# Bias of the gated units by a small matmul instead of a broadcast, and a first stage whose own rows stay unsplit

### What does this kernel compute?

```python
def rmsnorm(x, g):
    y = x * lax.rsqrt(jnp.mean(x * x, axis=-1, keepdims=True) + EPS)
    return y * g

for layer in range(2):                    # D = 1024, FFN_HIDDEN = 2816
    hn = rmsnorm(x, norm_mix_g[layer])
    if layer == 0:
        proj = hn @ a_w_in + a_b_in       # 1024 -> q, fz, i, g (1024 each), xq (512)
        m_out = hgrn2_mixer(proj[..., :-512], lb_all[0], a_onorm_g)
    else:
        proj = hn @ b_w_in + b_b_in       # 1024 -> a, gate (1024 each), xq (512)
        a, gate = jnp.split(proj[..., :-512], 2, axis=-1)
        u = a * jax.nn.sigmoid(gate)      # the gated units
        m_out = silu(layernorm(causal_conv31(u) + b_dw_b))
    kv = rmsnorm(mem, mem_norm_g) @ xattn_w_kv[layer]
    x_out = cross_attn(proj[..., -512:], kv[..., :512], kv[..., 512:])
    x = x + jnp.concatenate([m_out, x_out], axis=-1) @ w_out[layer]
    gu = rmsnorm(x, norm_ffn_g[layer]) @ ffn_w_gu[layer]
    x = x + (silu(gu[..., :2816]) * gu[..., 2816:]) @ ffn_w_down[layer]
return rmsnorm(x, final_norm_g)
```

### What was edited?

The bias of the gated units is no longer broadcast to 128 rows by DMA. Its 8 KB are loaded as four rows, split into a rounded row and the rest, and `unit_bias` puts them into PSUM by one single-pass matmul of 36 partitions (rows 0 to 3 the rounded part, 32 to 35 the rest, zeros between) ahead of each unit's product. For that x is scaled by row before it is turned, so that the product comes out scaled; the sigmoid reads PSUM directly and `unit_rows` is gone. The bank is then held until `unit` has read it. The final gain is loaded as 4 KB and spread over the partitions by eight small matmuls and two ScalarE copies. The first stage multiplies the own tile unsplit (`own_rows`), runs filler matmuls around its first turning, and orders the prior tiles' products by operand (`prior_rows`). Two splits, one load and one turning change places, and the filler ahead of the layer norm is two matmuls of 256 columns, not three of 512.

```diff
 WHOLE = [FIRST["conv"]] + list(range(FIRST["conv"] + 3, FIRST["xq1"] + 2)) + [FIRST["out1"], FIRST["out1"] + 1, FIRST["gu1"] + 1, FIRST["down1"] + 3]
 SPLIT = [n for n in range(NCH) if n not in WHOLE]
+SPLIT.insert(SPLIT.index(FIRST["conv"] + 1), SPLIT.pop(SPLIT.index(FIRST["vals1b"])))
 PLACE = {n: i for i, n in enumerate(SPLIT)}
...
-FETCHES.insert(FIRST["conv"] + 2, FETCHES.pop(FIRST["vals1b"]))
+FETCHES.insert(FIRST["conv"], FETCHES.pop(FIRST["vals1b"]))
...
-KEEP_UP = 3
+WARM_UP = 11
+KEEP_WARM = 7
+KEEP_UP = 2
...
+        bias_raw = place("bias_raw", [4, BLK], at=at_bias)
+        bias_sel = place("bias_sel", [36, 4, P], F32R, at=at_bias + 2048)
+        bias_pair = place("bias_pair", [36, BLK], F32R, at=at_bias + 4096)
+        bias_zero = place("bias_zero", [36, BLK], at=at_bias + 6144)
+        hn0 = place("hn0", [P, KT, P], at=at_f)
+        fin_parts = place("fin_parts", [KT, P], at=at_hn + 20 * KB)
...
-            return xs[:, :] if u == MAIN else source(u)
+            return xs[:, :] if u in (MAIN, MIX1) else source(u)
...
-                    sp.wait_ge(c_glu, 4)
+                    sp.wait_ge(chunk_done, FIRST["conv3"] + 2)
...
+                    sp.dma_start(bias_rows[:, :], rows_in[0:1, 0:2 * D].partition_broadcast(P)[:, 0, :]).then_inc(in_rows, 16)
                     sp.dma_start(mrow[:, :, :], mem.rearrange("t p d -> p t d")).then_inc(in_mem, 16)
-                    sp.dma_start(bias_rows[:, :], rows_in[0:1, 0:2 * D].partition_broadcast(P)[:, 0, :]).then_inc(in_rows, 16)
-                if n == FIRST["gu0"] + 4:
+                if n == FIRST["gu0"] + 8:
 
                     sp.wait_ge(v_done, 2 * TILES)
                     sp.wait_ge(g_row, 2)
                     sp.wait_ge(o_acc, 1)
                     sp.wait_ge(chunk_done, FIRST["out0"] + 2)
-                    sp.dma_start(bias_rows[:, :], rows_in[0:1, 2 * D:4 * D].partition_broadcast(P)[:, 0, :]).then_inc(in_rows1, 16)
+                    sp.dma_start(bias_raw[:, :], rows_in[0:1, 2 * D:4 * D].rearrange("a (j n) -> (a j) n", j=4)).then_inc(in_rows1, 16)
                 if n == FIRST["down1"]:
-                    sp.dma_start(fin_row[:, :], rows_in[0:1, 4 * D:5 * D].partition_broadcast(P)[:, 0, :]).then_inc(in_fin, 16)
+                    sp.wait_ge(ln_lo, 2)
+                    sp.dma_start(fin_parts[:, :], rows_in[0:1, 4 * D:5 * D].rearrange("a (k n) -> (a k) n", k=KT)).then_inc(in_fin, 16)
                 fetch(n)
...
             table_for(ACT.Sqrt)
             square(0)
             root(0)
+            norm_hi(0)
             hi(0)
-            norm_hi(0)
             square(1)
+            root(1)
             hi(1)
-            root(1)
             square(2)
+            norm_hi(1)
             root(2)
-            norm_hi(1)
...
+                if j == 6:
+                    act.wait_ge(bias_cleared, 1)
+                    act.wait_ge(in_rows1, 16)
+                    A(bias_pair[0:4, :], bias_raw[:, :], ACT.Copy).then_inc(bias_hi, 1)
...
+            hi(FIRST["vals1b"])
             table_for(ACT.Sqrt)
+            square(MIX1)
+            root(MIX1)
             hi(FIRST["conv"] + 1)
-            square(MIX1)
             for half in range(2):
                 ks = slice(4 * half, 4 * half + 4)
                 act.wait_ge(n_gain, 2 * MIX1 + half + 1)
                 A(hn1H[:, ks, :], hn1[:, ks, :], ACT.Copy).then_inc(unit_hi, 1)
-            root(MIX1)
             hi(FIRST["conv"] + 2)
-            hi(FIRST["vals1b"])
...
-                act.wait_ge(c_glu, j + 1)
-                A(glu[:, j % 2, 0:256], glu[:, j % 2, 0:256], ACT.Sigmoid).then_inc(c_sig, 1)
+                act.wait_ge(chunk_done, CONV[j] + 2)
+                if j >= 2:
+                    act.wait_ge(c_u, j - 1)
+                A(glu[:, j % 2, 0:256], ps[:, j % 2, 0:256], ACT.Sigmoid).then_inc(c_sig, 1)
...
-            hi(FIRST["out1"] + 3)
             act.wait_ge(ln_ms, 1)
             A(yrstd[:, :], yrstd[:, :], ACT.Sqrt).then_inc(ln_root, 1)
+            hi(FIRST["out1"] + 3)
...
+                if c == 4:
+                    for half in range(2):
+                        act.wait_ge(fin_spread, half + 1)
+                        A(fin_row[:, half * BLK:(half + 1) * BLK], ps[:, FIN_BANKS[half], :], ACT.Copy).then_inc(fin_copied, 1)
...
             def lo(n):
                 i = PLACE[n]
                 dve.wait_ge(hi_ready, i + 1)
+                if n == FIRST["i"]:
+                    dve.wait_ge(own_done, 1)
+                if n == FIRST["i"] + 1:
+                    dve.wait_ge(v_acc, 1)
...
-            V.memset(sm(ONE), 1.0).then_inc(one_set, 1)
-            mean(0)
-            scale(0)
-            dve.wait_ge(in_cst, 16)
-            norm_gain(0)
-            norm_lo(0, (0,))
-            lo(0)
-            norm_lo(0, (1,))
-            mean(1)
-            scale(1)
-            lo(1)
-            mean(2)
-            norm_gain(1)
-            scale(2)
-            norm_lo(1)
-            mean(3)
-            scale(3)
-            norm_gain(2)
-            norm_lo(2)
-            lo(2)
-            norm_gain(3)
-            norm_lo(3)
-            ahead(FIRST["i"])
...
+            V.memset(sm(ONE), 1.0).then_inc(one_set, 1)
+            mean(0)
+            scale(0)
+            dve.wait_ge(in_cst, 16)
+            norm_gain(0)
+            norm_lo(0)
+            mean(1)
+            scale(1)
+            lo(0)
+            norm_gain(1)
+            mean(2)
+            lo(1)
+            scale(2)
+            norm_lo(1)
+            mean(3)
+            norm_gain(2)
+            norm_lo(2)
+            scale(3)
+            norm_gain(3)
+            norm_lo(3)
+            lo(2)
+            value(0, 0)
+            ahead(FIRST["i"])
+
+            for t in range(1, TILES):
                 value(0, t)
...
+                if j == 4:
+                    dve.wait_ge(bias_blank, 1)
+                    V.tensor_copy(bias_pair[:, :], bias_zero[:, :]).then_inc(bias_cleared, 1)
+                    V.tensor_tensor(bias_sel[:, :, :], ident[0:36, 0:4].unsqueeze(2).broadcast_to([36, 4, P]),
+                                    ident[0:36, 32:36].unsqueeze(2).broadcast_to([36, 4, P]), ALU.add)
+                if j == 7:
+                    dve.wait_ge(bias_hi, 1)
+                    V.tensor_tensor(bias_pair[32:36, :], bias_raw[:, :], bias_pair[0:4, :].bitcast(F32), ALU.subtract).then_inc(bias_ready, 1)
...
+            lo(FIRST["vals1b"])
             dve.wait_ge(chunk_done, FIRST["vals1a"])
             renew(6)
+            mean(MIX1)
+            scale(MIX1)
+            norm_gain(MIX1)
             lo(FIRST["conv"] + 1)
-            norm_gain(MIX1)
-            mean(MIX1)
             for half in range(2):
                 ks = slice(4 * half, 4 * half + 4)
                 dve.wait_ge(unit_hi, half + 1)
                 V.tensor_tensor(hn1L[:, ks, :], hn1[:, ks, :], hn1H[:, ks, :].bitcast(F32), ALU.subtract).then_inc(unit_lo, 1)
             lo(FIRST["conv"] + 2)
-
-            def unit_rows(j):
-                dve.wait_ge(chunk_done, CONV[j] + 2)
-                if j >= 2:
-                    dve.wait_ge(c_u, j - 1)
-                V.scalar_tensor_tensor(out=glu[:, j % 2, :], in0=ps[:, j % 2, :], scalar=sm(RT, MIX1),
-                                       in1=bias_rows[:, j * BLK:(j + 1) * BLK], op0=ALU.mult, op1=ALU.add).then_inc(c_glu, 1)
 
             def unit(j):
-                V.scalar_tensor_tensor(out=urow[:, j % 2, :], in0=glu[:, j % 2, 256:], scalar=c1("valid"), in1=glu[:, j % 2, 0:256],
+                V.scalar_tensor_tensor(out=urow[:, j % 2, :], in0=ps[:, j % 2, 256:], scalar=c1("valid"), in1=glu[:, j % 2, 0:256],
...
+                if u == MIX1:
+                    pe.wait_ge(n_scaled, FFN0 + 1)
                 for half in range(2):
                     g = 2 * u + half
-                    if u >= FFN0:
+                    if u == FFN0:
...
-            def first_rows(c):
+            def own_rows(c, first, last):
 
                 n = FIRST["i"] + c
-                ks = range(4 * c, 4 * c + 4)
-                pe.wait_ge(n_hi, c + 1)
-                pe.wait_ge(hi_ready, PLACE[n] + 1)
-                for k in ks:
-                    mm(ps[:, 0, :], hnH[:, 0, k, :], part(n, k % 4)[0], start=(k == 0), stop=False)
-                pe.wait_ge(n_lo, c + 1)
-                for k in ks:
-                    mm(ps[:, 0, :], hnL[:, 0, k, :], part(n, k % 4)[0], start=False, stop=False)
-                for k in ks:
-                    ready(n, k % 4)
-                    ins = mm(ps[:, 0, :], hnH[:, 0, k, :], part(n, k % 4)[1], start=False, stop=(k == KT - 1))
-                if c == 1:
+                pe.wait_ge(n_gain, c + 1)
+                pe.wait_ge(landed[SLOT[n]], 16)
+                for kk in range(first, last):
+                    k = 4 * c + kk
```

(127 more changed lines are left out.)

### What does the profiler show before the change?

One profiled execution on the slowest core, in us unless ns is written; L12 is line 12 of the kernel. 1 busy time (PEld: TensorE's weight loads), 2 busy tenths in 40 slices (PEclk: granted clock), 3 DMA queues, 4 the chain that ended last, 5 costly groups with the idle time before them and its releaser, 6 DMA issues.

```text
span 485.6 us, 6772 instructions; the slowest of 8 cores (481.8 to 485.6 us)
## 1 busy us (share of the span) xinstructions
PE 457.0 (94%) x2232; PEld 361.8 (75%) x2232; DVE 368.9 (76%) x370; ACT 318.6 (66%) x414; POOL 22.2 (5%) x36
## 2 busy tenths in 40 slices
PE   1699999999999999999999999999999989999974
PEld 1588888888899899888788888875466558777652
DVE  2779655755586687867899998676796988999883
ACT  2655358632434447838977776666997859998572
POOL 0006200000000000000000000000330000000001
PEclk9999999999999999999999999999999999999998
DMA  7999169520089853699999999999999999999921
GB/s 204 326 316 332 51 179 313 201 88 0 0 248 327 294 173 95 175 271 340 337 343 337 336 345 340 326 337 345 340 329 339 343 333 327 335 284 341 335 86 23
DMA packets 17954, 126.20 MB, mean 260 GB/s; under 512 B 1984, under 2 KB 2112, under 8 KB 3072
## 3 DMA queue, kind: packets, MB, share of 16 engines
q1 hardware_dynamic: 17920, 125.76, 78.9%
HBM read 125.49 MB, written 0.26 MB: 259 GB/s over the span
## 4 chain that ended last, share of the span: by engine, by line
PE 71%; DMA 9%; ACT 8%; DVE 5%; issue 5%; SPq 1%; ACTq 0%; DVEq 0%
PE ps L1322 18%; PE ps L1324 17%; PE ps L1323 17%; DMA raw_more<-weights 7%; PE ps L1636 6%; ACT wH L538 5%; DMA raw<-weights 3%; PE ps L1475 2%; DVE wL L890 2%; DVE lo_more L890 1%; PE ps L1431 1%; PE ps L1342 1%; SPq L438 1%; PE ps L1328 1%; PE ps L1329 1%
## 5 line engine op out<-in xcount | busy, mean ns | idle before, releaser
L890 DVE TENSOR_TENSOR wL<-raw,wH 128x2048 fp32r<-128x2048 f32 x68 | 154.8, 2288 | 19.4 <-ACT wH L538 14.5
L538 ACT ACTIVATE wH<-raw 128x2048 fp32r<-128x2048 f32 x68 | 129.9, 1916 | 29.8 <-PE ps L1324 14.6
L890 DVE TENSOR_TENSOR lo_more<-raw_more,wH 128x2048 fp32r<-128x2048 f32 x34 | 77.5, 2286 | 7.2 <-ACT wH L538 7.2
L538 ACT ACTIVATE wH<-raw_more 128x2048 fp32r<-128x2048 f32 x34 | 64.9, 1914 | 4.6 <-PE ps L1324 2.4
L1322 PE MATMUL ps<-wH,hnH 128*128 128x512 f32 x96 | 38.4, 400 | 0.1
L1323 PE MATMUL ps<-wH,hnL 128*128 128x512 f32 x96 | 37.4, 390 | 0.0
L1322 PE MATMUL ps<-wH,hfH 128*128 128x512 f32 x88 | 35.4, 403 | 0.3 <-DVE lo_more L890 0.3
L1328 PE MATMUL ps<-wH,hf 128*128 128x512 f32 x84 | 34.3, 408 | 1.0 <-DVE wL L890 0.5
L1323 PE MATMUL ps<-wH,hfL 128*128 128x512 f32 x88 | 34.4, 391 | 0.0
L1324 PE MATMUL ps<-wL,hnH 128*128 128x512 f32 x80 | 31.2, 390 | 0.0
L1322 PE MATMUL ps<-hnH,wH 128*128 128x512 f32 x64 | 25.6, 400 | 0.0
(11 more groups left out here) (298 smaller groups left out, 988.7 us busy)
## 6 DMA issues: line engine op xcount, KB each, us to landing
raw<-weights SPq DMA_DIRECT2D x78, 1024.0 KB, 17.1
raw_more<-weights SPq DMA_DIRECT2D x36, 1024.0 KB, 17.8
bias_rows<-rows SPq DMA_DIRECT2D x2, 1024.0 KB, 17.6
xrow<-xw SPq DMA_DIRECT2D x3, 512.0 KB, 14.8
mrow<-mem SPq DMA_DIRECT2D x1, 1024.0 KB, 25.3
x<-xw SPq DMA_DIRECT2D x1, 512.0 KB, 4.7
fin_row<-rows SPq DMA_DIRECT2D x1, 512.0 KB, 24.9
out<-res SPq DMA_DIRECT2D x1, 256.0 KB, 3.0
```

The costliest lines, as they stand in the source:

```text
L538: A(wH[:, i % HI, :], raw_slots[SLOT[n]], ACT.Copy).then_inc(hi_ready, 1)
L890: V.tensor_tensor(lo_slots[SLOT[n]], raw_slots[SLOT[n]], wH[:, i % HI, :].bitcast(F32), ALU.subtract).then_inc(lo_ready, 1)
```

### How long did it take before?

| what | value |
|---|---|
| median of 3 runs | 486.23 us (486.02 to 487.54) |
| profiled execution | 487.15 us, span of the slowest core 485.6 us |
| TensorE busy | 457.0 us, 94% |
| VectorE busy | 368.9 us, 76% |
| ScalarE busy | 318.6 us, 66% |
| DMA | 126.20 MB, mean 260 GB/s |
| split, ScalarE, a chunk | 1916 ns, x68 and x34 |
| split, VectorE, a chunk | 2288 ns, x68 and x34 |

### What was predicted before the run?

It took TensorE as the bound from 75 to 180 us and the saturated weight stream from 216 us to the end; 4 (start) + 3.5 (bytes) + 0.5 (units and spreading) = 8 us faster, 478.2 us, range 474.8 to 482.2.

### Faster or slower?

The edit hardly moved the run time (-0.4%).

The changed kernel takes 485.19 us (median of 20 runs) against 486.50 us before (20 runs); the ratio is 0.996, 95% interval [0.9946, 0.9973]. So taken the medians are about 484.6 and 486.4 us, and by the ratio the change makes the kernel 1.9 us faster. The forecast was 8.

What follows compares the result with a forecast made beforehand.

Steps and rivals of the forecast that it cites:

- The start: First stage: own tile's rows unsplit let the prior tile's product begin near 20.5 us, not 25.22; 4 us gained.
- its main term: First stage, own tile's value rows: eight unsplit matmuls at 0.43 us take 3.4 us, replacing 24 split matmuls.
- The bytes: Two removed broadcasts, 1.05 and 0.52 MB, in or at the edge of the saturated stretch: 3.5 of 4.7 us gained at the end.
- The gated units and the spreading: Added bias matmuls and gain spreading against removed VectorE passes, filler matmuls and a split: 0.5 us gained in all.
- The units' share: Gated units: four single-pass bias matmuls add 0.9 us of TensorE; four VectorE passes go.
- The spreading's share: Final gain: spreading it adds about 1 us of TensorE, counted within the net 0.5 us gain.
- The way to a slower kernel that it named: Starved prior tiles, VectorE swallowing the saved bytes, new matmuls and longer-held banks on the path: 489 us; slower 0.03.
- the new matmuls, counted at 1.9 us: Bias matmuls and gain spreading on TensorE, 1.9 us, staying on the path in the slower case.

### Why was the prediction wrong?

It said 8 us faster (478.2 us, range 474.8 to 482.2) and the kernel became 1.9 us faster. The direction was right. The main cause of the small gain: the bias and the gain that left the DMA queue were put onto TensorE, which has no slack there. With the bias matmuls on 128 partitions and without the spreading of the gain, the kernel took 482.1 us where the changed kernel took 485.2 on the same chip, so these two places alone held 3.1 us. The second cause: the saved bytes, counted as 3.5 us, gave nothing on one chip and by an estimate some 1.5 on another.

- **The start: 4 us forecast, 2.9 to 3.2 measured.** Right in place and direction; its main term was mis-sized. The lead is 3.2 us at the first query row and 2.94 at layer 1, and with the first stage alone changed it reached the end: 482.1 us against 485.0. The forecast let the own tile's product take 3.4 us as eight unsplit matmuls at 0.43, and the prior tile's product begin near 20.5 us. An unsplit matmul is two instructions of 0.43 us, and the 16 have 7.46 us of the chain, more than the 24 split matmuls at 0.23 us that they replace (5.4 us, an estimate). The prior tile began at 21.81 us. The gain comes from elsewhere: before, the chain ran from 16.45 us through the splits on ScalarE and VectorE to the prior tile's turning at 24.12, and now TensorE no longer waits for them. That the sum came near with this term at half its size is in part luck. What the unsplit rows, the new order on the other engines and the filler matmuls each bring was not separated.

- **The bytes: 3.5 us forecast, 0 on one chip, by an estimate some 1.5 on another.** This step failed. With both broadcasts simply left out of the kernel before, the ratio was 0.9997, [0.9987, 1.0007]. The prediction read a full queue (338 GB/s) and a last chunk that takes 31.74 us to land as a bound, and put most of the saved transfer time at the end of the kernel. A landing of 31.74 us can also mean only that the load was asked for early. What counts is whether anything waits at the landing, and for how much longer than TensorE would keep it waiting anyway. On that chip nothing did: with only the first stage changed, and both broadcasts in place, no core waited for a chunk after 370 us. In the profile of the kernel before, chunks did land late. Its slowest core waited 8.3 us for them; its tail, from the last silu to the last squaring, took 25.84 us where a core with 0.9 us of waits had 23.37. There the broadcasts can matter, but less than forecast: on another chip the whole change, relieved of its extra cost on TensorE, was 4.5 us faster than before (482.1 against 486.6), and the first stage accounts for 2.9 to 3.2 of that. The rest, 1.3 to 1.6 us, is an estimate of what the bytes and the absent waits gave; no run removed the broadcasts alone there with a time that counts. The spreading then took 1.7 us in the same stretch.

- **The gated units and the spreading: 0.5 us gain forecast for the two together, 3.0 us loss measured.** The units' share: from the squaring in layer 1 to the fourth unit the stage grew from 35.33 to 38.54 us; from there to the layer norm's root it fell from 22.41 to 20.46. That is 1.3 us lost. The forecast had 0.9 us for four bias matmuls at 0.23; they cost 2.5, the main term of the loss. A matmul of 36 partitions between neighbours of 128 took 0.43 us, and its successor took 0.20 us more. With zeros on the other partitions, the same product took 0.23 us and nothing was late: 1.5 us of the stage came back. The weight loads show where: on 36 partitions the load began with its matmul, 0.35 us late, and the next load 0.25 us late; on 128 both began 0.23 us ahead of their matmuls. The Trainium skill, page TensorEngine Tiling (Array Packing), section Key Properties, says that a change of tiling mode (not just of the tile) drains TensorE. The late loads fit that if 36 partitions count as another mode than 128, which no row shows. A further 0.5 us is TensorE waiting for the scaled x: squaring, root and scaling now lie ahead of the turning (4.6 us from the last product to the turning), and the matmuls put in between last 4.1. Of the 2.0 us gained behind the units, which come from four VectorE passes, a split moved and less filler together, the runs do not say what each brought.

- **The spreading's share: "about 1 us" of TensorE, set off against savings elsewhere; 1.7 measured and on the path.** Eight small matmuls, 16 instructions, took 1.98 us in a tail in which TensorE was busy 44.40 of 45 us, and the product behind them 0.1 us more (3.63 for 3.54); leaving them out shortened the tail by 1.73.

- **The way to a slower kernel that it named.** It feared that splits held back for the own rows starve the prior tiles. That did not come true: the start gained its 3 us. It also feared that the new matmuls, counted at 1.9 us, stay on the path. They did, at 2.5 and 2.0 us.

### What carries over to other kernels?

A saturated transfer queue is no bound until something is late because of it: look at the waits at the landings, and at how much TensorE would still have to do if the landing were free. Even a wait can cost nothing: with the first stage alone changed, one core waited 2.40 us for a chunk and its tail was 23.36 us, as without. Before work moves from DMA to TensorE, price it by rows of the same shape, count instructions and not calls (an unsplit matmul is two here), and ask whether TensorE has a gap at that place. A small matmul among full ones is worth padding with zeros to the shape of its neighbours; here that took it from 0.63 to 0.23 us.

### What did the runs show that was not expected?

The smaller matmul was the dearer one: the same product cost 0.63 us on 36 partitions, with its successor's delay, and 0.23 us on 128.

TensorE's busy time rose from 457.0 to 467.0 us while the kernel became faster. The 10 us lie in the first 30 us (15.95 busy before, 26.48 after), where filler and unsplit matmuls fill what was idle; from 320 to 480 us it is 152.36 and 152.45. The Trainium skill, page Trainium Kernel Development and Optimization, section Performance Expectations, calls matmul busy time a bad metric of closeness to the roofline, and these two traces agree.

Which core is slowest depends on more than the program. In the profile of the kernel before it was core 7, by its waits for landings. Core 4 was held up by a dip of the clock near the layer norm. The rows are core 1, then core 4: the window, busy us and count of TensorE, weight loads, VectorE, ScalarE and GpSimd, then the granted clock, 1.00 and 0.75 of full. It had stretches at each of its two levels, 2.4 and 1.2 GHz, on core 4.

```profile
376.00:384.00 8.00, 8.00 (x26) 4.58 (x25) 7.79 (x9) 6.76 (x9) 0.00 (x0) 1.00 1.01 333
...
376.00:384.00 8.00, 8.00 (x15) 3.28 (x15) 7.67 (x9) 6.45 (x9) 0.00 (x0) 0.75 1.01 321
```

At the root of the layer norm core 4 was 0.4 us behind core 1, at the split of the feed-forward's input 3.0. Ahead of the dip TensorE did the same on both, short matmuls with two waits of 0.25 and 0.57 us, and the traces do not show why only one clock fell. Such dips lengthen the way to the last silu by 1 to 3 us. They struck two cores of eight in this profile, five with the first stage alone, four without the broadcasts, and none in the two profiles of the changed kernel; but two of eight in that kernel with cheaper bias and no spreading, so its new order does not exclude them. The time of the kernel is that of the slowest core, so waits and dips hide differences of a microsecond between kernels, and stages compared over all cores show them.
